# A two-layer decoder step on eight cores: sixteen constant products at the start, one attention item's second part placed earlier, and a gate tile moved to the end of its sums

### Which function is being tuned?

```python
def chunk_spatial_gate(u, vn, w_s, b_s):
...
    mixed = jnp.einsum('gij,ncjgd->ncigd', w, vc) + b_s[:, :L].T[None, None, :, :, None]
    return u * mixed.reshape(n, t, B_WIDTH)
...
        h = rms_norm(x, p['norm1_g'][i])
        if i % N_MIXERS == 0:
...
            z = h @ p['w_in_a'][a]
            q, k, v, xq = jnp.split(z, [A_Q, A_Q + A_KV, A_Q + 2 * A_KV], axis=-1)
...
        else:
...
            z = h @ p['w_in_b'][b]
            uv, xq = z[..., :2 * B_WIDTH], z[..., 2 * B_WIDTH:]
            u, v = jnp.split(jax.nn.gelu(uv, approximate=False), 2, axis=-1)
            vn = rms_norm(v, p['v_norm_b'][b])
            o = chunk_spatial_gate(u, vn, p['w_s_b'][b], p['b_s_b'][b])
...
        xo = memory_attention(xq, mk, mv)
        x = x + jnp.concatenate([o, xo], axis=-1) @ w_out
...
        yf, cst = conv_ffn(x, p['norm2_g'][i], p['w_ffn_in'][i], p['conv_w'][i],
                           p['conv_b'][i], p['w_down'][i], prefix)
        x = x + yf
```

### What does the change do?

Sixteen instead of ten constant products run at the start. In layer 0 the second part of `win_ext` (item 6) follows its first part directly, ahead of the transposes and the filler of that tick; before, it came behind the filler. In layer 1 tile 5 of the gate goes last in the `out` blocks' order, and the multiplications of tiles 3, 1 and 4 and the last `gate_sum` come ahead of the eviction of u's tile 5.

```diff
-OUT_ORDER = [list(range(KD)), [6, 7, 0, 2, 3, 5, 1, 4]]
+OUT_ORDER = [list(range(KD)), [6, 7, 0, 2, 3, 1, 4, 5]]
...
         on(i, "scores")
         on(i - 3, "values")
-
-        narrow = 0 <= i - 3 < len(ITEMS[l]) and ITEMS[l][i - 3][0] in ("win_ext", "mem_ext")
+        if (l, i - 3) == (0, 6):
+            on(6, "more_values")
+
+        narrow = 0 <= i - 3 < len(ITEMS[l]) and (l, i - 3) in ((0, 9), (1, 2))
         on(i - 2, "turn")
...
     s.append(("gate_mul", 0))
     s.append(("gate_mul", 2))
     s.append(("gate_sum", 1))
+    s.append(("gate_mul", 3))
+    s.append(("gate_sum", 2))
+    s.append(("gate_mul", 1))
+    s.append(("gate_mul", 4))
     evict("u", 1, 5)
     s.append(("gelu", "u", 5))
-    s.append(("gate_mul", 3))
-    s.append(("gate_sum", 2))
-    for t in (5, 1, 4):
-        s.append(("gate_mul", t))
+    s.append(("gate_mul", 5))
     out_and_ffn(1)
...
             pe.wait_ge(zeroed, 1)
-            for _ in range(10):
+            for _ in range(16):
                 pe.matmul(ps[:, B_STAT, 0:P], ones[:, :], ones[:, :], start=True, stop=True)
```

### What did one profiled run look like?

The page is one execution under the profiler, slowest core; times in us unless marked ns, Lnnn a source line. Parts: engine busy times, 40 slices in busy tenths (PEclk is TensorE's granted clock), DMA queues, the critical chain, the costliest instruction groups (busy, mean ns, idle before and its releaser), DMA issues.

```text
span 410.7 us, 8451 instructions; the slowest of 8 cores (406.8 to 410.7 us)
## 1 busy us (share of the span) xinstructions
PE 403.7 (98%) x3244; PEld 383.4 (93%) x3244; DVE 163.5 (40%) x518; ACT 102.4 (25%) x237; POOL 68.5 (17%) x235
## 2 busy tenths in 40 slices
PE   7999999999999999999999999999999999999997
PEld 6998777778999999999999997989999999999997
DVE  3467867544643333333111145644433333330000
ACT  3123155432232222122000136621522222220000
POOL 1059920000012222222000000000122212220000
DMA  7999999613899999999999996589999999999700
GB/s 211 304 337 334 275 316 270 231 53 101 249 291 322 267 292 299 277 258 269 264 292 308 300 327 203 156 179 269 311 299 298 284 284 294 269 251 269 245 15 14
DMA packets 31847, 103.56 MB, mean 252 GB/s; under 512 B 4000, under 2 KB 5792, under 8 KB 31680
## 3 DMA queue, kind: packets, MB, share of 16 engines
q1 hardware_dynamic: 29088, 100.09, 81.9%
q10 hardware_dynamic: 2720, 2.94, 2.3%
HBM read 100.37 MB, written 2.90 MB: 251 GB/s over the span
## 4 chain that ended last, share of the span: by engine, by line
PE 90%; DVE 5%; DMA 2%; issue 1%; ACT 1%; SPq 0%; ACTq 0%; DVEq 0%
PE ps L687 81%; DVE rt L1171 2%; DMA w<-in_w 2%; PE ps L799 2%; PE ps L852 1%; PE ps L759 1%; PE ps L715 1%; PE ps L838 1%; PE ps L773 1%; PE ps L871 0%; DVE z L1190 0%; ACT rt L950 0%; DVE z L1175 0%; DVE sq L1139 0%; ACT L981 0%
## 5 line engine op out<-in xcount | busy, mean ns | idle before, releaser
L687 PE MATMUL ps<-h,w 128*128 128x134 f32 (+2 forms) x1824 | 224.0, 284 | 1.7 <-DMA w<-in_w 1.6
L687 PEld LDWEIGHTS ps<-h,w 128*128 128x128 f32 x1824 | 218.3, 192 | 6.2 <-DMA w<-in_w 2.2
L687 PE MATMUL ps<-g,w 128*128 128x134 f32 x704 | 81.0, 277 | 0.0
L687 PEld LDWEIGHTS ps<-g,w 128*128 128x128 f32 x704 | 80.8, 189 | 0.0
L1008 ACT ACTIVATE c_buf<-a_buf,cst 128x136 f32<-128x136 f32 x44 | 22.0, 500 | 84.5 <-DVE a_buf L1103 82.7
L618 POOL COPY state_out<-a_buf 128x4 f32<-128x4 f32 x44 | 8.2, 186 | 208.0 <-DVE a_buf L1103 208.0
L1090 DVE TENSOR_TENSOR x<-x,ps 128x134 f32<-128x134 f32 (+1 forms) x32 | 9.4, 294 | 79.9 <-PE ps L687 79.8
L1102 DVE TENSOR_TENSOR a_buf<-ps,factors 128x4 f32<-128x4 f32 x44 | 7.2, 163 | 78.1 <-PE ps L687 77.6
L687 PEld LDWEIGHTS ps<-z,w 128*128 128x128 f32 x256 | 30.0, 190 | 1.4 <-DVE z L1318 0.7
L687 PE MATMUL ps<-z,w 128*128 128x136 f32 (+1 forms) x256 | 30.7, 279 | 0.6 <-DVE z L1318 0.5
L687 PE MATMUL ps<-hm,w 128*128 128x256 f32 x128 | 30.0, 380 | 0.0
(11 more groups left out here) (138 smaller groups left out, 266.6 us busy)
## 6 DMA issues: line engine op xcount, KB each, us to landing
w<-in_w SPq DMA_DIRECT2D x169, 512.0 KB, 5.9
w<-in_w SPq DMA_DIRECT2D x16, 384.0 KB, 5.6
mem_x<-in_mem_t SPq DMA_DIRECT2D x1, 1024.0 KB, 19.8
x<-in_x_t SPq DMA_DIRECT2D x2, 272.0 KB, 5.0
out_y<-x ACTq DMA_DIRECT2D x4, 136.0 KB, 1.8
w<-in_w SPq DMA_DIRECT2D x2, 256.0 KB, 6.3
x_halo<-in_x_halo SPq DMA_DIRECT2D x2, 256.0 KB, 14.8
s_mk<-in_s_mk SPq DMA_DIRECT2D x1, 512.0 KB, 13.1
```

The lines of the kernel that those rows point to most:

```text
L687: ins = pe.matmul(unit_out(b), w[:, n % RING, (k - k0) * P:(k - k0 + 1) * P], operand, start=(k0 + i == 0), stop=(k0 + i == end))
```

### What were the times without the change?

| what | value |
|---|---|
| time, median of 3 runs | 413.37 us (412.89 to 413.53) |
| the profiled execution | 412.42 us; span of its slowest core 410.7 us |
| TensorE products busy, core 1 | 403.7 us (98%) |
| VectorE, ScalarE, GpSimd busy | 40%, 25%, 17% |
| DMA | 103.56 MB, mean 252 GB/s |
| chain that ended last | PE 90%, DVE 5%, DMA 2%, ACT 1%, issue 1% |

### What was expected?

TensorE, busy 98% of the span, was taken to bound the kernel; 0.7 + 0.5 + 1.2 = 2.4 us on the slowest core, taken as 2.3, gave 411.1 us, between 410.0 and 412.3.

### Faster or slower?

The kernel now needs 0.64% less time.

The changed kernel takes 410.40 us (median of 10 runs) and the kernel before, run beside it, 413.05 us: ratio 0.9936, 95% interval 0.9923 to 0.9950, or 2.6 us (2.1 to 3.2). The profiled execution took 409.88 us; its longest span is 408.1 us (core 5), against 410.7 us before.

The account below looks back on a forecast made before the run.

Parts of the forecast that it names:

- The wait in layer 0: Layer 0, ahead of item 7's values: item 6's second part moved ahead of the filler lets output copies finish under it, 0.7 us gained.
- The wait for gate tile 5: Out block waiting for gate tile 5's late eviction and gelu: tiles 1 and 4 go ahead, 0.5 us gained on every core.
- The constants bridge the gap ahead of the first weights: At the start: six more constant products bridge the gap, so TensorE's pace should rise before the first weights come; 1.2 us gained.
- way to no gain: At the start: pace stays low, six products cost 2.8 us, waits absorb 1.6, the remaining 1.2 eats the waits' gain: 413.3 us.
- the slow cores are those whose pace has not yet risen: Opening: cores 0 and 1 run one and a half units at half pace, reach the norm's sum near 13.3 us, have longest spans.
- The 1.2 us for the start: Core 1's opening: norm's sum reached near 12.1 us instead of 13.3, 1.2 us gained, less if another core's weights come later.
- limited by weights: Core 1's opening: second half taken at 9.48 us and the next at about 11.0, limited by weights as on core 2.

### Why was the prediction right, and where its steps were off?

The forecast was 411.1 us, between 410.0 and 412.3, which took 2.3 us off the earlier median of 413.37; measured were 410.40 us against 413.05 beside it, 2.6 us less. The cause has two parts. The two moves (item 6's second part and gate tile 5) take two TensorE bubbles off every core, 1.4 us in the profiles; the six more constants take half-pace stretches out of the opening of the slowest core, 1.1 us. With the moves alone, at ten constants, the kernel gained 1.6 us (0.8 to 2.3), with the constants alone 1.1 us (0.6 to 1.7), and with the whole change 2.6 us.

**The wait in layer 0** was put at 0.7 us: the values of item 7 waited for the output copies of item 6, whose second part came behind the filler. With the part ahead of the filler the wait is gone on all cores. With that part alone put back the wait of 0.7 us is there again, and every core takes 0.65 us longer from the first product of the memory projection, near 37 us, to its end. Right.

**The wait for gate tile 5** was put at 0.5 us, and the gate's new order gave 0.75 us (370.8 us behind that product with the constants alone, 370.05 with constants and gate order). The mechanism was right, the term too small: it was read from the products' row (0.54 us idle), whose modelled ends reach into the bubble. The weight loads' row beside it said 0.74 us, and the first out block became 2.85 - 2.11 = 0.74 us shorter. Which of the two helped, the order of the sums or the earlier multiplications, was not tried.

**The constants bridge the gap ahead of the first weights, so the pace rises before they come:** right as far as it goes. In the changed kernel all eight cores run their first 24 real records at full pace, 0.14 to 0.16 us each, where cores 0 and 1 took 0.24 to 0.27; core 1 comes to the norm's sum at 12.29 us where about 12.1 was forecast. The forecast's way to no gain, six more products at half pace for 2.8 us, did not happen: on core 1 sixteen constants take 6.35 us instead of ten in 4.64.

**That the slow cores are those whose pace has not yet risen** was the step that fell short. It described cores 0 and 1 of the one profiled execution; already there cores 5 and 6, with a mean clock of 0.996, came to the norm's sum at 12.36 and 12.86 us, later than the 10.4 to 11.9 that the forecast gave for the rest. In 37 executions 170 of 296 core spans of the kernel before carry a clock that fell, and such a core was the slowest in 35 of the 37. Where in the span it fell is known for the profiled executions: in the opening. There the pace rises, TensorE finishes the first half of the first weight unit, waits for the second half and runs at a granted clock of 0.50 for some 3 us. Core 5 of the kernel before, by stretch (busy us and records, granted clock, DMA share, GB/s), shows it after a wait of 2.65 us that ends at 9.04:

```profile
9.00:10.00 1.00, 0.95 (x8) 1.00 0.95 307
10.00:11.00 1.00, 0.62 (x6) 0.95 0.81 266
11.00:12.00 1.00, 1.00 (x6) 0.50 0.91 270
12.00:13.00 1.00, 1.00 (x6) 0.50 0.94 328
13.00:14.00 1.00, 1.00 (x7) 0.50 1.40 381
```

The fall comes two microseconds after the wait is over. The Trainium skill describes such a loss in "TensorE: Matmul & The Clock Gate", section "HAM oscillation — how this bites in real kernels": a wait for operands lets the clock drop, and the next tile starts slowly. The trace of core 5 agrees on the drop, with 0.50 granted from 11 to 14 us behind the 2.65 us wait, but not on the moment: the first eight records behind the wait still took 0.15 us each. Not every such wait did it, since core 5 of the changed kernel waited 2.45 us and kept 1.00.

A longer kind shows on core 0 of the kernel with the moves alone: 0.50 from before 9 us to 15 us and a mean of 0.992. Of the 170 low spans 51 list such a mean (0.991 or 0.992), and they hold the slowest core of 24 of the 37 executions; with sixteen or twenty-two constants none of 288 core spans does.

On one of the two chips, cores of the kernel before with a low clock averaged 410.0 us and the others 408.0. With the constants alone the share of low clocks there went from 55% (92 of 168) to 15% (14 of 96); with the moves alone it stayed at 58%. By these numbers a core gains 0.40 x 2.0 = 0.8 us on average, an estimate that puts the whole 2.0 us down to the clock, though such cores may also have had later weights; the mean span of all cores fell from 409.1 to 408.4 with the constants alone. This, and the opening of cores whose pace had not risen, is where the 1.1 us come from; how they divide was not measured. Why the clock falls less often is argued, not shown: sixteen constants end about 7 us into the span, so the first half is multiplied later, and the wait for the second half averaged 1.5 us on 16 profiled cores with ten constants, 1.2 us on 24 with sixteen and 0.1 us on 8 with twenty-two. The longer run of work ahead of the wait may do it as well.

**The 1.2 us for the start** were right as a size (1.1 us with the constants alone), but not as core 1's story, so the size owes something to luck: in the profiled execution after the change core 5 got its second half only at 10.75 us and came to the sum at 13.01, hardly earlier than core 1's 13.27 before. That "limited by weights" can be any core was named in the prediction only as a reservation.

What stays open: in layer 0 the granted clock also fell to 0.50 near 85 us, right behind item 6's eight narrow products, on 3 of the 32 cores profiled with both parts of item 6 together and on none of 24 profiled with the filler between them. A fall costs 1.6 us on the core that has one. Whether placing the products together brings it on is not shown. Spreading those products was not tried.

### What carries over to other kernels?

Where one engine is busy 98% of the span, list its waits with what ended each, and shorten the chain behind them by moving steps that are ready earlier; size such a bubble by the weight loads' idle time and by the length of the block, not by the products' idle time alone. For the start, look at every core and at many executions: here the slowest core was mostly one with a clock that fell (35 of 37 executions), which the one profiled execution, with core 1 the slowest at a clock of 1.00, did not show. Filler products ahead of the first weights helped here only when there were enough of them: with both moves ten were worth no more than none (411.28 and 411.54 us), six more were worth 1.1 us without the moves, and twenty-two gave no more than sixteen (410.39 and 410.40); differences under about 1 us between these runs are not resolved.

### What did the runs show of the hardware that was not expected?

- The granted clock fell to 0.50 while TensorE was 100% busy: on core 0 of the changed kernel behind two microseconds of products with 24 columns, for a little over 3 us, 1.6 us of time. It happened on 3 of 32 cores that were profiled with this order; one of the three holds the only low clock among the 80 core spans of the kernel without constants.
- A fall behind a wait can come after the work has resumed: on core 5 of the kernel before products ran from 9.04 us on at 0.15 us each, with one more wait of 0.38 us, and the clock fell near 11 us. On core 0 with the moves alone it came in the wait itself, between 8 and 9 us.
- The clock's row reads 1.00 on core 1 of the kernel before although its first 24 records took 0.25 to 0.27 us each: before the first rise the pace shows in the durations only. In the kernel without constants the cores start so, and only 1 of 80 core spans lists a low clock.
